# Warming TensorE with zeros, splitting the first loads over two queues and moving the first norm in a three-pass fp32 encoder step

### Which function is being tuned?

```python
def rmsnorm(x, g):
    return x * rsqrt(mean(x * x, axis=-1) + 1e-6) * g

def half_swiglu(x, norm_g, w_in, w_out):
    h = rmsnorm(x, norm_g)
    gate, up = split(h @ w_in, 2, axis=-1)
    return x + 0.5 * ((silu(gate) * up) @ w_out)

def macaron_layer(x, ...):
    x = half_swiglu(x, *ffn1)      # w_in (1024, 5632), w_out (2816, 1024)
    x = x + token_mixing(x, ...)   # gated linear attention + sliding-window attention
    x = half_swiglu(x, *ffn2)
    return x                       # then a final rmsnorm
```

### What was edited?

- TensorE waits for a memset of `fs` and then multiplies zeros, `WARM = 8` times in plain fp32 (128x128 by 128x512), into `norm_bank`.
- The first two of four transfers of x are issued by ScalarE on its own queue; the weights of units 0 and 1 and the last two of x stay on SyncE's.
- ScalarE makes `hH` (a scaled copy) and VectorE only `hL`; the products with `hL` trail those with `hH` by two k. The low parts of weight units 0 and 1 move from GpSimd to VectorE.
- ScalarE makes its squares after the splits of units 2 and 3, and TensorE's first norm product comes behind the third block instead of ahead of it.
- The load of `state_s` (512 KB) moves from the start to the mixing stage. A table for ln and exp is loaded at the start.

```diff
--- before.py
+++ after.py
@@ -231,6 +231,7 @@
 RAW, RAW_GROWN = 4, (4, 3, 2, 2)
 WPARTS, WPARTS_LATE = 4, 2
 AHEAD, AHEAD_LATE, AHEAD_DVE = 3, 5, 3
+FIRST, WARM = 5, 8
 
 
 def slots(grow, none=()):
@@ -263,7 +264,7 @@
 
 def low_on_pool(u):
 
-    return u < U_LATE or (u < U_F2I and "." not in MIX_UNITS[u - U_MIX])
+    return 2 <= u < U_LATE or (u < U_F2I and "." not in MIX_UNITS[u - U_MIX])
 
 
 LOW_RANK = [sum(low_on_pool(v) == low_on_pool(u) and v not in NATIVE for v in range(u + 1)) for u in range(N_UNITS)]
@@ -274,9 +275,9 @@
     return AHEAD if u < U_LATE else AHEAD_LATE
 
 
-def at_step(far):
-
-    found, done = [], far(0) - 1
+def at_step(far, first):
+
+    found, done = [], first - 1
     for u in range(N_UNITS):
         end = min(u + far(u), N_UNITS - 1)
         found.append(list(range(done + 1, end + 1)))
@@ -284,8 +285,8 @@
     return found
 
 
-SPLITS_AT = at_step(ahead)
-LOWS_AT = at_step(lambda u: AHEAD_DVE)
+SPLITS_AT = at_step(ahead, FIRST)
+LOWS_AT = at_step(lambda u: AHEAD_DVE, AHEAD_DVE)
 
 
 def build(nc, a, outs):
@@ -458,6 +459,9 @@
         s_gla_row = sem("s_gla_row")
         s_fin_row = sem("s_fin_row")
         s_h = sem("s_h")
+        s_high = sem("s_high")
+        s_state = sem("s_state")
+        s_warm = sem("s_warm")
         s_sq = sem("s_sq")
         s_nrm = sem("s_nrm")
         s_acc = sem("s_acc")
@@ -564,9 +568,9 @@
                 sp.dma_start(raw[s][:, 0:n], src).then_inc(s_raw[s], 16)
 
             sp.dma_start(vec[:, :], vectors).then_inc(s_vec, 16)
-            for i in range(KD // 2):
-                if i < 2:
-                    load(i)
+            load(0)
+            load(1)
+            for i in range(2, KD // 2):
                 sp.dma_start(xT[:, 2 * i:2 * i + 2, :], x_in[:, 2 * i:2 * i + 2, :]).then_inc(s_x[i], 16)
             for u in range(2, N_UNITS):
                 load(u)
@@ -668,14 +672,25 @@
 
             def first_blocks():
 
+                pe.wait_ge(s_warm, 1)
+                for i in range(WARM):
+                    mm(norm_bank[:, :], fs[:, 0:P], fs[:, :])
+
+                def lows_of_x(k):
+                    pe.wait_ge(s_h, k + 1)
+                    for u in range(2):
+                        mm(banks[u][:, :], parts(u)[0][:, k * P:(k + 1) * P], hL[:, k], start=False, stop=False)
+
                 for k in range(KD):
-                    pe.wait_ge(s_h, k + 1)
+                    pe.wait_ge(s_high, k + 1)
                     for u in range(2):
                         if k == 0:
                             pe.wait_ge(s_wH, SPLIT_RANK[u])
-                        high = parts(u)[0][:, k * P:(k + 1) * P]
-                        mm(banks[u][:, :], high, hH[:, k], start=(k == 0), stop=False)
-                        mm(banks[u][:, :], high, hL[:, k], start=False, stop=False)
+                        mm(banks[u][:, :], parts(u)[0][:, k * P:(k + 1) * P], hH[:, k], start=(k == 0), stop=False)
+                    if k >= 2:
+                        lows_of_x(k - 2)
+                for k in (KD - 2, KD - 1):
+                    lows_of_x(k)
 
                 for u in range(2):
                     pe.wait_ge(*parted(u))
@@ -683,8 +698,6 @@
                         m = mm(banks[u][:, :], parts(u)[1][:, k * P:(k + 1) * P], hH[:, k], start=False,
                                stop=(k == KD - 1))
                     m.then_inc(s_unit, 1)
-                pe.wait_ge(s_const, 32)
-                norm(0)
 
             for kind, name, units, b in STEPS:
                 if kind == "F1I":
@@ -692,6 +705,9 @@
                         first_blocks()
                     elif name != (0, 1):
                         full_block(b, units, hH, hL)
+                    if name == (1, 0):
+                        pe.wait_ge(s_const, 16)
+                        norm(0)
                 elif kind == "F1O":
                     full_block(b, units, hidH, hidL, FO_SPLIT, (s_hid, 0))
                 elif kind == "NM":
@@ -852,6 +868,7 @@
                     pe.wait_ge(*emptied("KT", 0))
                     pe.wait_ge(*emptied("VT", 2 * name + 1, 2))
                     pe.wait_ge(*emptied("PS", name))
+                    pe.wait_ge(s_state, 16)
                     v = gvo[0:NO, name * GDV:(name + 1) * GDV]
                     out = bank_free(b)
                     mm(out[0:NO, 0:GDV], A[0:NO, name, :], v, stop=False)
@@ -899,16 +916,23 @@
                 link(act.activation(rstd[:, :], norm_bank[:, :], ACT.Ln, scale=1.0 / D, bias=eps))
                 act.activation(rstd[:, :], rstd[:, :], ACT.Exp, scale=-0.5).then_inc(s_rstd, 1)
 
+            for i in range(2):
+                act.dma_start(xT[:, 2 * i:2 * i + 2, :], x_in[:, 2 * i:2 * i + 2, :]).then_inc(s_x[i], 16)
+            act.preload_act_table_set("natural_log_exp_and_others")
             split(0)
-            split(1)
-            act.dma_start(tab[:, :], table).then_inc(s_const, 16)
-            act.dma_start(state_s[:, :, :], state_in).then_inc(s_const, 16)
+            act.wait_ge(s_vec, 16)
             for k in range(KD):
                 act.wait_ge(s_x[k // 2], 16)
+                act.activation(hH[:, k], xT[:, k], ACT.Copy, scale=vec[:, G_FFN1 + k:G_FFN1 + k + 1]
+                               ).then_inc(s_high, 1)
+                if k == 0:
+                    split(1)
+            act.dma_start(tab[:, :], table).then_inc(s_const, 16)
+            for u in range(2, FIRST - 1):
+                split(u)
+            for k in range(KD):
                 square(0, k)
-                if k == KD - 3:
-                    for u in range(2, AHEAD):
-                        split(u)
+            split(FIRST - 1)
             for kind, name, units, b in STEPS:
                 for u in units:
                     for v in SPLITS_AT[u]:
@@ -953,6 +977,7 @@
                     act.wait_ge(s_unit, U_MIX)
                     act.dma_start(gup[:, :], gate_up).then_inc(s_mixin, 16)
                     act.dma_start(cvc[:, :], cache_v).then_inc(s_mixin, 16)
+                    act.dma_start(state_s[:, :, :], state_in).then_inc(s_state, 16)
                     for g in range(SKV):
                         rows = slice(g * SHD, (g + 1) * SHD)
                         act.dma_start(kst_s[rows, g, 0:WIN], cache_kT[rows, :]).then_inc(s_mixin, 16)
@@ -1088,13 +1113,19 @@
                 return dve.tensor_copy(dst[:, OWN:NO], src[:, S0:W0])
 
             dve.wait_ge(s_vec, 16)
+            dve.memset(fs[:, :], 0.0).then_inc(s_warm, 1)
+            low(0)
             for k in range(KD):
-                dve.wait_ge(s_x[k // 2], 16)
-                split_in(k, G_FFN1)
+                if k == 1:
+                    low(1)
+                dve.wait_ge(s_high, k + 1)
+                dve.scalar_tensor_tensor(out=hL[:, k], in0=xT[:, k], scalar=vec[:, G_FFN1 + k:G_FFN1 + k + 1],
+                                         in1=hH[:, k].bitcast(F32), op0=ALU.mult, op1=ALU.subtract
+                                         ).then_inc(s_h, 1)
             for k in range(1, KD):
                 add_squares(0, k)
             link(dve.tensor_scalar(negsink, sink, -1.0, None, ALU.mult))
-            dve.wait_ge(s_const, 32)
+            dve.wait_ge(s_const, 16)
 
             for kind, name, units, b in STEPS:
                 for u in units:
```

### Where does the old version spend its time?

How to read it: one execution, slowest core, us unless ns; L and a number is a source line. 1 busy time by engine, 2 the same in 40 slices (tenths; PEclk the granted TensorE clock), 3 DMA queues, 4 the chain that set the end, 5 groups by cost and what they waited for, 6 DMA issues and landing times.

```text
span 732.5 us, 7928 instructions; the slowest of 8 cores (728.6 to 732.5 us)
## 1 busy us (share of the span) xinstructions
PE 704.0 (96%) x2977; PEld 513.4 (70%) x2977; DVE 418.2 (57%) x627; ACT 242.1 (33%) x305; POOL 240.9 (33%) x104
## 2 busy tenths in 40 slices
PE   4899999999999999999999999999999999999995
PEld 2588888888888888888888656776776645566663
DVE  4686546446455451122116476789952487788894
ACT  2622222222222212222213244334122334755664
POOL 2265544544444444434443453425432000000000
PEclk9999999999999999999999999999999999999998
DMA  8343223223223233332333444442767399999992
GB/s 260 119 144 116 86 87 115 86 87 108 93 88 90 82 98 91 92 107 80 96 99 101 130 143 149 167 145 87 230 171 229 92 305 328 344 314 343 334 324 100
DMA packets 33078, 114.69 MB, mean 157 GB/s; under 512 B 4352, under 2 KB 4960, under 8 KB 33040
## 3 DMA queue, kind: packets, MB, share of 16 engines
q1 hardware_dynamic: 31040, 111.05, 47.6%
q10 hardware_dynamic: 2000, 3.13, 1.4%
HBM read 112.56 MB, written 1.70 MB: 156 GB/s over the span
## 4 chain that ended last, share of the span: by engine, by line
PE 80%; DMA 8%; DVE 7%; ACT 1%; issue 1%; SPq 0%; DVEq 0%; ACTq 0%
PE bank L593 78%; DMA raw<-f 5%; DMA raw<-mix 2%; DMA xT<-x 1%; DVE A L1376 1%; DVE hL L1050 1%; DVE sqsum L1056 1%; PE bank L659 1%; ACT wH L888 1%; DVE osHL L1076 0%; PE norm_bank L593 0%; DVE wL L1043 0%; SPq L564 0%; DVE hH L1049 0%; PE bank L809 0%
## 5 line engine op out<-in xcount | busy, mean ns | idle before, releaser
L587 POOL TENSOR_TENSOR wL<-raw,wH 128x1024 fp32r<-128x1024 f32 (+1 forms) x100 | 240.7, 2411 | 316.1 <-ACT wH L888 316.1
L888 ACT ACTIVATE wH<-raw 128x1024 fp32r<-128x1024 f32 (+1 forms) x168 | 174.2, 1045 | 241.1 <-PE bank L593 134.2
L593 PE MATMUL bank<-hH,wH 128*128 128x512 f32 (+1 forms) x472 | 190.9, 404 | 11.0 <-DVE hL L1050 10.8
L593 PE MATMUL bank<-hL,wH 128*128 128x512 f32 (+1 forms) x472 | 186.4, 395 | 0.0
L593 PE MATMUL bank<-hH,wL 128*128 128x512 f32 (+1 forms) x472 | 182.9, 393 | 0.0
L593 PEld LDWEIGHTS bank<-hH,wH 128*128 128x128 f32 x472 | 89.7, 190 | 36.8 <-DVE hL L1050 13.6
L593 PEld LDWEIGHTS bank<-hL,wH 128*128 128x128 f32 x472 | 89.9, 191 | 21.8 <-issue 1.5
L593 PEld LDWEIGHTS bank<-hH,wL 128*128 128x128 f32 x472 | 89.2, 189 | 21.2
L1043 DVE TENSOR_TENSOR wL<-raw,wH 128x1024 fp32r<-128x1024 f32 x68 | 81.2, 1222 | 16.2 <-ACT wH L888 15.0
L593 PE MATMUL bank<-wH,hO 128*96 128x512 f32 x204 | 70.5, 427 | 0.3 <-DVE wL L1043 0.2
L593 PE MATMUL bank<-hidH,wH 128*128 128x512 f32 x176 | 69.5, 395 | 0.0
(11 more groups left out here) (237 smaller groups left out, 678.4 us busy)
## 6 DMA issues: line engine op xcount, KB each, us to landing
raw<-mix SPq DMA_DIRECT2D x75, 512.0 KB, 5.7
raw<-f SPq DMA_DIRECT2D x66, 512.0 KB, 17.5
raw<-f1i SPq DMA_DIRECT2D x44, 512.0 KB, 3.3
raw<-f1o SPq DMA_DIRECT2D x16, 448.0 KB, 3.3
raw<-f1o SPq DMA_DIRECT2D x8, 512.0 KB, 3.5
xT<-x SPq DMA_DIRECT2D x4, 512.0 KB, 9.8
tab<-table ACTq DMA_DIRECT2D x1, 626.5 KB, 8.5
state_s<-state ACTq DMA_DIRECT2D x1, 512.0 KB, 11.1
```

The lines of the kernel that those rows point to most:

```text
L587: pool.tensor_tensor(low[:, 0:n], raw[RAW_SLOT[u][0]][:, 0:n], high[:, 0:n].bitcast(F32), ALU.subtract).then_inc(s_low_pool, 1)
L593: return pe.matmul(out, lhsT, rhs, start=start, stop=stop, skip_group_check=True)
L888: act.activation(wH[s][:, 0:n], raw[RAW_SLOT[u][0]][:, 0:n], ACT.Copy).then_inc(s_wH, 1)
```

### What were the times without the change?

| | before |
|---|---|
| time, median of 3 | 736.11 us (735.83 to 751.87) |
| the profiled execution's own time | 734.33 us |
| span of its slowest core | 732.5 us |
| spans of the eight cores | 728.6 to 732.5 us |
| granted TensorE clock, mean of a core | 0.993 to 0.998 |
| PE busy | 704.0 us (96%) |
| DVE, ACT, POOL busy | 418.2, 242.1, 240.9 us |
| chain that ended last | PE 80%, DMA 8%, DVE 7% |

### What was predicted before the run?

TensorE bounds the kernel at 96% of the span; from full speed at 12.7 us, 11.1 + 5.6 + 0.9 us reach 30.3 instead of about 36.8. Saving 6.5: 736.1 - 6.5 = 729.6 us, range 726.8 to 732.8.

### Faster or slower?

The edit hardly moved the run time (-0.45%).

| | before | after |
|---|---|---|
| time, median of 7 | 735.83 us | 732.30 us (730.4 to 735.13) |
| ratio of the times, 95% interval | | 0.9955 [0.9943, 0.9968], so 3.3 us less |
| span of the profiled execution's slowest core | 732.5 us | 729.8 us |
| spans of the eight cores, mean | 731.4 us | 727.4 us (724.5 to 729.8) |
| PE, DVE, ACT, POOL busy | 704.0, 418.2, 242.1, 240.9 us | 705.6, 410.8, 246.6, 240.6 us |

A forecast was written before the change was run, and what follows sets the result against it.

The forecast's parts named there:

- TensorE should not idle 2.7 us for the squares: Before the first norm product: TensorE idles 2.7 us for the squares, part of the loss in the first 37 us.
- The other half of the step: After the idle for the squares, TensorE runs slowly again through the norm and six more matmuls.
- ScalarE's 0.63 us a high part against TensorE's 0.93: At the start on x: ScalarE makes each high part faster than TensorE uses it, so x should be there.
- they could start at 3.8 us: At the kernel's start: the zeros wait only for the gain vector and a memset, an estimated 3.8 us.
- TensorE turn to x at 12.7 us: After the eight products of zeros, TensorE starts on x at about 12.7 us, at full speed.
- a forecast of 8.9: Length of the eight products of zeros: 2.3 in about 4 us at low clock, the other 5.7 in 4.9 us.
- both first weights and x at hand by 12.7 us: When the zeros end, x and both weights should be there, so TensorE need not wait.
- The zeros' worth: Zeros at the start raise TensorE's clock before x; an experiment's text puts the prediction at about 2 us of low clock saved.
- the way to a slower kernel that the prediction named: Zeros don't raise the clock, run 14.8 us to 18.6, x starts slow and loses another 2; time 737.5 us.
- kept its lead: After the front, 1560 matmuls follow without a break and later transfers move along, so the 6.5 us saved is kept.

### Why was the prediction right in direction and too large in size?

The forecast was 729.6 us, 6.5 us less than before; measured was 732.30 us, 3.3 us less by the ratio. The time lay inside the stated range, and a little over half of the gain came.

**Main cause of the gain: the norm's move.** That TensorE should not idle 2.7 us for the squares was right. With only the norm product moved behind the third block, and units 3 and 4 split ahead of it, the kernel before went to 0.9961 [0.9948, 0.9975] of its time, 2.9 us less; the whole change reached 0.9955 [0.9943, 0.9968]. TensorE's wait at this place went from 2.5 to 0.9 us in the mean of the cores, and the long run ended 2.2 us earlier. The other half of the step, that the norm and six more matmuls run on the low clock, was read from core 0 and holds for cores 0, 4 and 7 alone, where the norm took 1.85 to 2.05 us. On the other five it took 1.10, and TensorE waited about 0.57 us for a low part before the fourth block instead. Core 1 before, timeline of TensorE:

```profile
29.50 1.10 PE L593 MATMUL norm_bank<-sqsum,tab 128*128 128x512 f32 x2 [2.70 <-DVE sqsum L1056]
```

From the start of the norm to the end of the long run it was 366.7 to 366.9 us on the three cores and 365.9 on the five, so the low clock cost the three 0.8 to 1.0 us. Most of what the move won is the idle time.

**Main cause of the missing gain, 1.7 us: hL came late, and it was not priced.** The prediction set ScalarE's 0.63 us a high part against TensorE's 0.93 and took it that x would never be waited for. It left out VectorE's row of `hL`. On core 0 the first `hL` took 2.35 us instead of 0.74, the last ended at 23.5 us, and TensorE waited 0.63 and 2.03 us. The reason is that unit 0's low part had stayed on GpSimd by an index below zero, and the prediction, like the description of the change, read the diff as moving it. VectorE's `hL` reads two tensors in SBUF, and started inside a GpSimd subtraction it ended about 0.6 us behind it, at 13.49 us for 12.93. With that unit put on VectorE, by one bound in one condition, every `hL` took 0.74 to 0.75 us, the wait vanished on all eight cores, and the long run of matmuls ended at 390.7 us instead of 392.5. The time itself went to 0.9941 [0.9920, 0.9961] of that before, 1.0 us less than the changed kernel's 0.9955 and inside the intervals, so the 1.7 us rest on the traces. The Trainium skill's page "SBUF — State Buffer", under "SBUF: two separate sides", calls the pair of ports that VectorE and GpSimd share an exclusive lock, taken for a whole instruction by whichever starts first, and counts VectorE operations with two SBUF inputs among those that need it, against a GpSimd operation that reads SBUF. The trace agrees: 2.35 us for an operation of 0.74 that began 0.57 us into GpSimd's 2.36.

**Second, 1.0 us: the zeros were mistimed.** The estimate that they could start at 3.8 us was too early: they began at 4.81 to 6.19 us, mean 5.4. They wait for the gain vector, 20 KB, which landed 1.6 to 2.3 us after its issue in the kernel before and 3.4 to 4.7 us after it in the changed kernel, where ScalarE issues two transfers of x in the same microsecond. With the norm moved alone, and all these loads still on one queue, it took 1.7 to 1.9 us. The forecast had TensorE turn to x at 12.7 us; it did so at 13.1 to 14.9, mean 14.0. The lengths of the products were right, 1.7 us on the low clock and then 0.86, but the share of each was not the same on all cores: from the first product of zeros to the first matmul with x it was 8.1 to 9.6 us, mean 8.6, for a forecast of 8.9. On the repaired kernel with eight products, and GpSimd held back until `hL` is made, the first blocks ended 11.2 us behind the zeros on every core, so there the zeros' end set them. With three products left out TensorE turned to x at 12.2 us in the mean instead of 14.1, and the long run ended at 389.7 us instead of 390.7; the other 0.9 us were lost again, most of them on cores 0, 4 and 6, which then waited for the high part of the second weights.

**Third, the rest, some 0.8 us:** the forecast had both first weights and x at hand by 12.7 us. With two queues, ScalarE's first split began at 9.44 us on core 0, where it had begun at 5.90, and the first high part was ready at 11.1 us where VectorE alone had made it by 9.8. Even in the kernel with five products core 0 waited 1.55 us for the high part of unit 1. Whether the second queue is the reason, here and for the gain vector, was not tried by itself: the table loaded at the start and the moved load of `state_s` changed with it.

Together: forecast for the end of the long run 395.4 - 6.5 = 388.9 us; repaired and with five products 389.7; repaired with eight 390.7; as changed 392.5.

**The zeros' worth was overrated.** They do raise the clock: on core 0 the weight loads of the zeros came every 0.85 us until 7.66 us and every 0.43 us from 8.34 us, a factor of two, as between the levels of 1.2 and 2.4 GHz:

```profile
6.80 0.34 PEld L597 LDWEIGHTS norm_bank<-fs 128*128 128x128 f32 x1 [0.52 <-issue]
7.66 0.34 PEld L597 LDWEIGHTS norm_bank<-fs 128*128 128x128 f32 x1 [0.52 <-issue]
8.34 0.19 PEld L597 LDWEIGHTS norm_bank<-fs 128*128 128x128 f32 x1 [0.34 <-issue]
8.77 0.19 PEld L597 LDWEIGHTS norm_bank<-fs 128*128 128x128 f32 x1 [0.24 <-issue]
```

So the way to a slower kernel that the prediction named (zeros that leave the clock low) did not come about. But in the changed kernel the long run ends at 392.5 us with them and 392.3 without, since they took about as long as they saved and `hL` was waited for in any case; the mean span of the cores over all counted executions was 1.3 us shorter with them, so their worth there is between nothing and about 1 us. With `hL` repaired, five were worth 1.4 us at the end of the long run and 1.8 in the mean span; for eight the 0.4 us at the end of the long run are too little to be told from nothing.

**What was right besides:** the long run followed without a break and kept its lead, and the gain at its end passed to the time in all seven kernels within 0.8 us, though the late stages wait for transfers (DMA is 13% of the chain that ended last).

### What carries over to other kernels?

Price every engine in a chain that feeds TensorE, not only the first: here 0.63 us a part on ScalarE hid a row of `hL` that ended at 23.5 us. When work is moved off an engine so that two no longer meet, look in the trace whether it did move; one condition that wrapped round a list cost 1.7 of the 3.6 us that were missing at the end of the long run. Filler that holds a clock up has to end when the real work is ready, so reckon from when it can start, which is the landing of its own input, to when the real work is there, and test the kernel without it. Read a step from more than one core: the slow norm that core 0 showed was on three cores of eight.

### What was not expected of the hardware?

- One collision grows. The first `hL` lost 1.6 us to GpSimd, which pushed the row into GpSimd's next two subtractions; the last seven then took 6.87 us on four cores and 8.97 on the other four, against 4.72 with the first collision gone. A loss of 1.6 us became one of 5 us at the row's end (23.5 against 18.5 us on core 0).
- The same wait cost the clock on one core and not on another. After 2.02 us on core 2 of the changed kernel the next 16 matmuls took 4.97 us instead of 3.89, and after 2.03 us on core 0 they took 3.89; after 2.7 us in the kernel before, the norm took 1.85 to 2.05 us on cores 0, 4 and 7 and 1.10 on cores 1, 3 and 6. After the waits of 0.39 to 1.34 us of the kernel with the norm moved alone no core was slower. Core 2 of the changed kernel:

```profile
24.50 1.22 PE L597 MATMUL bank<-hL,wH 128*128 128x512 f32 x2 [2.02 <-DVE hL L1122]
25.52 4.97 PE L597 MATMUL bank<-hH,wL 128*128 128x512 f32 x16
```

- The granted clock in the table by stretches is 1.00 for the first 10 us of the changed kernel and for 10 to 15 us of the kernel before, where the pace of the records shows the low level (0.85 us a record of zeros; 0.43 us a matmul). Soon after a start, the pace is what to read.
- The changed kernel spreads more: its seven executions took 730.4 to 735.13 us, where six of the seven of the kernel before lay between 735.5 and 736.5. The groups of cores with one long `hL` more or less, 2.1 us apart at the row, can't be the whole reason: the kernel with GpSimd held back and no zeros, in which no `hL` is late, took 729.25 to 733.83 us. It was not followed further.
